# Pointwise convolution in eight blocks, residuals accumulated in PSUM, and a token-major store

**Trace summary.** How to read it: one execution, slowest core, us unless ns; L and a number is a source line. 1 busy time by engine, 2 the same in 40 slices (tenths; PEclk the granted TensorE clock), 3 DMA queues, 4 the chain that set the end, 5 groups by cost and what they waited for, 6 DMA issues and landing times.

```text
span 469.5 us, 5073 instructions; the slowest of 8 cores (461.5 to 469.5 us)
## 1 busy us (share of the span) xinstructions
PE 343.4 (73%) x1733; PEld 114.2 (24%) x1733; DVE 236.9 (50%) x613; ACT 133.9 (29%) x361; POOL 116.3 (25%) x179
## 2 busy tenths in 40 slices
PE   6999788486797795677578768598865287566664
PEld 3434444351121111111101112255633011110110
DVE  1553642835945773378434343349354397434442
ACT  2153442643412141114211111144241424211111
POOL 2221000161334233232323230006104333423200
PEclk9999999978769758777966577889895555955555
DMA  7999999999999999999999999999972999999992
GB/s 192 284 329 339 330 328 326 329 342 316 337 344 305 331 339 343 281 345 339 340 282 336 336 341 296 315 316 341 340 234 87 304 325 342 341 339 343 339 336 120
DMA packets 27403, 145.92 MB, mean 311 GB/s; under 512 B 3184, under 2 KB 3568, under 8 KB 15088
## 3 DMA queue, kind: packets, MB, share of 16 engines
q0 software_dynamic: 14128, 100.67, 65.1%
q1 hardware_dynamic: 13248, 44.92, 29.4%
HBM read 145.44 MB, written 0.13 MB: 310 GB/s over the span
## 4 chain that ended last, share of the span: by engine, by line
DMA 41%; PE 31%; DVE 15%; ACT 7%; issue 5%; POOL 0%; SPq 0%; DVEq 0%; POOLq 0%; ACTq 0%
DMA sb_arena<-uv,sb_idx 40%; PE wide L522 8%; PE bank L627 7%; DVE sb_junk L1206 5%; PE bank L686 2%; PE wide L617 2%; PE bank L688 1%; DVE sb_arena L1441 1%; PE bank L703 1%; DMA sb_ring<-w_in 1%; ACT sb_wv L964 1%; PE bank L500 1%; PE wide L545 1%; DVE sb_arena L359 1%; PE bank L742 1%
## 5 line engine op out<-in xcount | busy, mean ns | idle before, releaser
L1206 DVE SCALAR_TENSOR_TENSOR sb_junk<-wide,sb_arena 128x1024 bf16<-128x1024 f32 x96 | 117.6, 1224 | 140.9 <-DMA sb_arena<-uv,sb_idx 105.3
L627 PE MATMUL bank<-sb_arena,sb_wv 128*64 128x512 f32 (+1 forms) x512 | 127.1, 713 | 81.1 <-ACT sb_wv L964 79.2
L470 POOL DMA_INDIRECT sb_arena<-uv,sb_idx x96 | 92.2, 960 | 251.0 <-PE bank L627 164.6
L617 PE MATMUL wide<-sb_stack,sb_sel 96*128 96x512 bf16 x192 | 80.1, 513 | 6.3 <-issue 6.3
L957 ACT ACTIVATE sb_acts<-sb_dots 128x1 f32<-128x1 f32 x96 | 19.5, 203 | 202.9 <-DVE sb_junk L1206 202.8
L627 PEld LDWEIGHTS bank<-sb_arena,sb_wv 128*64 128x64 f32 (+1 forms) x512 | 21.8, 152 | 148.6 <-ACT sb_wv L964 142.7
L522 PE MATMUL wide<-sb_ring,sb_h_win 128*64 128x256 f32 (+1 forms) x384 | 42.2, 414 | 6.0 <-ACT sb_stack L911 2.3
L617 PEld LDWEIGHTS wide<-sb_stack,sb_sel 96*128 96x128 bf16 x192 | 12.6, 107 | 97.7 <-issue 83.0
L964 ACT ACTIVATE sb_wv<-sb_gate_w,sb_acts 128x4 f32<-128x4 f32 x96 | 28.5, 297 | 3.2
L522 PEld LDWEIGHTS wide<-sb_ring,sb_h_win 128*64 128x64 f32 (+1 forms) x384 | 22.7, 138 | 20.6 <-issue 4.4
L359 POOL TENSOR_TENSOR sb_arena<-sb_arena,sb_consts 128x992 f32<-128x992 f32 x3 | 6.5, 2164 | 39.9 <-DVEq L1446 39.9
(11 more groups left out here) (246 smaller groups left out, 334.2 us busy)
## 6 DMA issues: line engine op xcount, KB each, us to landing
sb_ring<-w_q SPq DMA_DIRECT2D x32, 512.0 KB, 18.6
sb_ring<-pw SPq DMA_DIRECT2D x20, 512.0 KB, 17.9
sb_ring<-w_in SPq DMA_DIRECT2D x8, 512.0 KB, 16.7
sb_ring<-w_out SPq DMA_DIRECT2D x8, 512.0 KB, 20.4
sb_ring<-w_in SPq DMA_DIRECT2D x8, 336.0 KB, 7.9
sb_keys<-keys SPq DMA_DIRECT2D x2, 1024.0 KB, 18.8
sb_ring<-pw POOLq DMA_DIRECT2D x1, 2048.0 KB, 32.0
sb_arena<-uv,sb_idx POOLq DMA_INDIRECT x96, 20.6
```

Source lines behind the costliest of these rows:

```text
L470: pool.indirect_dma_start(uv[n % UV][0:r, :], None, t[f"uv{layer}"], bass.IndirectOffsetOnAxis(ap=idx[0:r, sg, q:q + 1], axis=0)).then_inc ...
L617: a = pe.matmul(wide[n % 2][:, cols], sel[layer][:, col * P:(col + 1) * P], stack[which][:, cols], start=True, stop=True)
L627: a = pe.matmul(bank[0][tile * slots:(tile + 1) * slots, 0:width], wv[:, n % WV, at:at + slots], uv[n % UV][:, D + width * tile:D + width ...
L1206: dve.scalar_tensor_tensor(out=junk[:, :], in0=wide[n % 2][:, :], scalar=1.0, in1=uv[n % UV][:, 0:D], op0=ALU.mult, op1=ALU.mult, accum_ou ...
```

**Timings so far.**

- median of 3 runs: 471.97 us (469.87 to 473.47)
- profiled execution, its own time: 471.31 us
- its span on the slowest core: 469.5 us (all cores 461.5 to 469.5)
- busy: TensorE, VectorE, ScalarE, GpSimd: 343.4, 236.9, 133.9, 116.3 us
- mean granted TensorE clock, core 0: 0.770 of full speed
- chain that ended last, by engine: DMA 41%, TensorE 31%, VectorE 15%, ScalarE 7%, issue 5%
- last layer-0 dot product begins: 300.14 us
- pw1 begins, pw2 begins: 306.95 us, 335.53 us
- first gather of layer 1: 357.87 us

**Computes.**

```python
def conformer_conv(h, w_pw1, b_pw1, w_dw, b_dw, norm_gain, w_pw2, b_pw2):
    z = h @ w_pw1 + b_pw1
    a, g = jnp.split(z, 2, axis=-1)
    z = a * jax.nn.sigmoid(g)
    z = depthwise causal convolution of z, 31 taps, + b_dw
    z = jax.nn.silu(rms_norm(z, norm_gain))
    return z @ w_pw2 + b_pw2

def peer_layer(h, w_q, sub_keys, expert_u, expert_v):
    # per token: 8 heads, 16 best of 16384 experts each, gate = softmax
    act = jax.nn.gelu(einsum('thkd,td->thk', expert_u[idx], h))
    return einsum('thk,thkd->td', gate * act, expert_v[idx])

def reference(x, ...):
    x = x + parallel_gmlp_mla(rms_norm(x, ...), ...)   # layer 0
    x = x + peer_layer(rms_norm(x, ...), ...)
    x = x + conformer_conv(rms_norm(x, ...), ...)      # layer 1
    x = x + peer_layer(rms_norm(x, ...), ...)
    return x
```

**Modification.** pw1 is cut into eight blocks of 128 columns a tile, one chunk of values and its gate each. GpSimd multiplies chunk 7 too, and VectorE gates the odd chunk right behind the product of the even one. The residuals of both expert layers and of pw2 are put into the PSUM bank by products with the identity ahead of the other terms, so that the bank holds the new residual stream; VectorE multiplies the gains straight from PSUM and ScalarE copies the stream to SBUF behind the norm's square root. The last layer's sum is copied out once by VectorE and stored token-major; the host puts it in order. The table for Sqrt is loaded by ScalarE at the end of layer 0, and one run of dummy products is shorter by one. Two pairs of semaphores of the attention are merged, in the same order of waits.

```diff
-WARM_BEHIND = {5: 3, 6: 2}
-POOL_CHUNKS = (1, 3, 5)
+WARM_BEHIND = {5: 2, 6: 2}
+POOL_CHUNKS = (1, 3, 5, 7)
...
-("pw1", 4, SLOT, 256)
+("pw1", 8, SLOT, 128)
...
+        def window_turned():
+            return bank[2][:, :].rearrange("p (c t k) -> p t c k", t=2, k=SLOT)
+        def own_turned():
+            return by_tile(bank[6 + BLOCKS["pw2"][0] % 2], "pw2", OWN)
...
# SyncE, the store
-            sp.wait_ge(S("y_added"), 2)
-            sp.dma_start(t["out"], x_own[:, :, :]).then_inc(S("stored"), 16)
+            sp.wait_ge(S("y_out"), 2)
+            sp.dma_start(t["out"], y_tok[:, 0:D * OWN // P]).then_inc(S("stored"), 16)
...
# TensorE, the expert layers: residual() ahead of the first value(), which no longer starts the bank
+            def residual(x):
+                for tile in range(P // slots):
+                    for c in range(D * slots // P // P):
+                        pe.matmul(bank[0][tile * slots:(tile + 1) * slots, c * P:(c + 1) * P], x[:, tile * (D * slots // P // P) + c, :],
+                                  ident[:, :], start=c == 0, stop=False)
...
-                    value(n, q, step == 0 and m == 0, nxt is None)
+                    if step == 0 and m == 0:
+                        if layer:
+                            pe.wait_ge(S("x_own_new"), 2)
+                        residual((x_own if layer else x_win)[:, :, :])
+                    value(n, q, nxt is None)
...
+            if layer:
+                return
             pe.wait_ge(S("y_out"), layer + 1)
...
# TensorE, the convolution
-            for b in range(1, 4):
-                multiply(pe, "pw1", b, h_win, range(2))
+            for b in range(1, KC):
+                multiply(pe, "pw1", b, h_win, range(3))
                 turn(pe, "pw1", b - 1)
-                multiply(pe, "pw1", b, h_win, range(2, KC))
-            turn(pe, "pw1", 3)
+                multiply(pe, "pw1", b, h_win, range(3, KC))
+            turn(pe, "pw1", KC - 1)
             keep_warm(pe, 4, 0)
+            blk = BLOCKS["pw2"][0]
+            pe.wait_ge(S("block_copied"), blk - 1)
+            pe.wait_ge(S("x_own_new"), 1)
+            for tile in range(4):
+                for c in range(2):
+                    pe.matmul(bank[4 + blk % 2][tile * 32:(tile + 1) * 32, c * P:(c + 1) * P], x_own[:, 2 * tile + c, :], ident[:, :],
+                              start=c == 0, stop=False)
...
-            multiply(pe, "pw2", 0, conv_h, range(KC))
+            multiply(pe, "pw2", 0, conv_h, range(KC), summed=True)
...
# ScalarE, norm of layer 1's experts (the norm of the convolution is written in the same way, with x_win and n2)
-            act_norm(act, g, (x_own if layer else x_win)[:, :, :], slots, (S(f"n{g}_h"), 2))
+            if layer:
+                act.wait_ge(S("n3_h"), 2)
+                act.activation(h_of(sq_win[:, :, 0:OWN]), own_turned(), ACT.Square).then_inc(S("n3_sq"), 1)
+                act.wait_ge(S("n3_ssq"), 1)
+                act.activation(tok_std[:, 3:4], bank[3][:, 67:68], ACT.Sqrt, bias=eps[:, :], scale=1.0 / D).then_inc(S("n3_std"), 1)
+                act.activation(h_of(x_own[:, :, :]), own_turned(), ACT.Copy).then_inc(S("x_own_new"), 1)
...
# ScalarE, end of an expert layer
-            act.wait_ge(S("uv_used"), GROUPS * (STEPS[0] * layer + STEPS[layer]))
-            width = D * slots // P
-            act.activation(y_tok[:, 0:width], bank[0][:, 0:width], ACT.Copy).then_inc(S("y_out"), 1)
+            if layer == 0:
+                act.activation(warm[:, 1:2], warm[:, 0:1], ACT.Sqrt)
+                act.wait_ge(S("uv_used"), GROUPS * STEPS[0])
+                act.activation(y_tok, bank[0][:, :], ACT.Copy).then_inc(S("y_out"), 1)
...
# VectorE, end of an expert layer
-                dve.wait_ge(S("y_turned"), layer + 1)
...
-                    add_half(x, y, half)
-                    if layer == 0:
-                        gained(2, x, half)
-                    else:
-                        dve.sem_inc(S("y_added"), 1)
+                if layer:
+                    dve.wait_ge(S("uv_used"), GROUPS * sum(STEPS))
+                    dve.tensor_copy(y_tok[:, 0:D * OWN // P], bank[0][:, 0:D * OWN // P]).then_inc(S("y_out"), 1)
+                    return
+                dve.wait_ge(S("y_turned"), 1)
+                for half in range(2):
+                    c = slice(4 * half, 4 * half + 4)
+                    dve.tensor_tensor(h_win[:, c, :], window_turned()[:, half], norm_gain[:, 2, c].unsqueeze(2).broadcast_to([P, 4, SLOT]),
+                                      ALU.mult).then_inc(S("n2_h"), 1)
...
# VectorE, the convolution
-            for b in range(4):
-                glu(b)
-                chain(conv_products(dve, 2 * b))
+            for c in range(0, KC, 2):
+                glu(c)
+                chain(conv_products(dve, c))
+                glu(c + 1)
                 dve.sem_inc(S("even_mul"), 1)
-                summed(2 * b)
-                if b:
-                    summed(2 * b - 1)
-            chain(conv_products(dve, 7))
+                summed(c)
+                if c:
+                    summed(c - 1)
             summed(7)
...
-                add_half(x_own[:, :, :], y, half)
-                gained(3, x_own[:, :, :], half)
+                c = slice(4 * half, 4 * half + 4)
+                dve.tensor_tensor(h_of(h_win[:, c, 0:OWN]), own_turned()[:, 2 * half:2 * half + 2],
+                                  h_of(norm_gain[:, 3, c].unsqueeze(2).broadcast_to([P, 4, OWN])), ALU.mult).then_inc(S("n3_h"), 1)
```

More of the change, by code:

```diff
@@ L125 @@
 BLOCKS, _at = {}, 0
-for _name, _n, _slots, _width in (("w_out", 1, SLOT, 512), ("w_q0", 4, SLOT, 256), ("pw1", 4, SLOT, 256), ("pw2", 1, 32, 256),
+for _name, _n, _slots, _width in (("w_out", 1, SLOT, 512), ("w_q0", 4, SLOT, 256), ("pw1", 8, SLOT, 128), ("pw2", 1, 32, 256),
                                   ("w_q1", 2, 32, 256)):
@@ L350, in queries_of, with h_of @@
             return q_heads[:, 0:LISTS * SLOTS[layer]].rearrange("p (l k) -> p l k", k=SLOTS[layer])
+        def window_turned():
+            return bank[2][:, :].rearrange("p (c t k) -> p t c k", t=2, k=SLOT)
+        def own_turned():
+            return by_tile(bank[6 + BLOCKS["pw2"][0] % 2], "pw2", OWN)
+        def h_of(v):
+            return v.rearrange("p (t c) k -> p t c k", c=2)
         def conv_tile(c):
@@ L507, in pe_ssq, with multiply @@
             a.then_inc(S(f"n{g}_ssq"), 1)
-        def multiply(pe, name, b, src, chunks):
+        def multiply(pe, name, b, src, chunks, summed=False):
             at, _, slots, width, span = BLOCKS[name]
@@ L522, in multiply @@
                     a = pe.matmul(bank[4 + blk % 2][tile * slots:(tile + 1) * slots, 0:width], src[:, k, 0:slots],
-                                  slab(name, n)[:, col:col + width], start=k == 0, stop=k == KC - 1)
+                                  slab(name, n)[:, col:col + width], start=k == 0 and not summed, stop=k == KC - 1)
                 if (pos + span) % SLAB == 0:
@@ L619, in broadcast, with value @@
                 a.then_inc(S("h_spread"), 1)
-            def value(n, q, first_one, last_one):
+            def residual(x):
[3 more added lines that the diff above has]
+                                  ident[:, :], start=c == 0, stop=False)
+            def value(n, q, last_one):
                 pe.wait_ge(S("wv_ready"), n + 1)
@@ L627, in value @@
                     a = pe.matmul(bank[0][tile * slots:(tile + 1) * slots, 0:width], wv[:, n % WV, at:at + slots],
-                                  uv[n % UV][:, D + width * tile:D + width * (tile + 1)], start=first_one, stop=last_one)
+                                  uv[n % UV][:, D + width * tile:D + width * (tile + 1)], start=False, stop=last_one)
                 a.then_inc(S("uv_used"), 1)
@@ L673, in pe_peer @@
             a.then_inc(S("y_turned"), 1)
-            if layer == 0:
-                keep_warm(pe, 1, 1)
+            keep_warm(pe, 1, 1)
         @block.tensor
@@ L914, in split @@
                     act.activation(stack[i][0:rows, :], rest[i][0:rows, :], ACT.Copy).then_inc(S(f"part{n}"), 1)
-            act_norm(act, g, (x_own if layer else x_win)[:, :, :], slots, (S(f"n{g}_h"), 2))
+            if layer:
[4 more added lines that the diff above has]
+                act.activation(h_of(x_own[:, :, :]), own_turned(), ACT.Copy).then_inc(S("x_own_new"), 1)
+            else:
+                act_norm(act, g, x_win[:, :, :], slots, (S("n1_h"), 2))
             def block_staged(b):
@@ L1015, in _ @@
                 a.then_inc(S("k_sq"), 1)
[L1017 to L1020, removed]
+            act.wait_ge(S("qk_ss"), 1)
+            act.activation(stat[:, 5, 0:4], stat[:, 4, 0:4], ACT.Sqrt, bias=eps[:, :], scale=1.0 / QK).then_inc(S("qk_std"), 1)
+            act.wait_ge(S("qk_ss"), 2)
+            act.activation(stat[:, 8, :], stat[:, 7, :], ACT.Sqrt, bias=eps[:, :], scale=1.0 / QK).then_inc(S("qk_std"), 1)
             act.wait_ge(S("qT_t"), 1)
```

(55 more changed lines are left out.)

**Estimate beforehand.** Gathers bound most of the kernel, but from layer 0's last value product to layer 1's first gather one chain over the engines sets the time. The savings summed to 5.3 us, giving 466.7 us, range 463.5 to 470.5 us.

**Outcome.** The edit saved 0.56% of the run time.

The changed kernel takes 469.18 us (median of 13 runs, 466.09 to 474.19) against 472.07 us for the kernel before (13 runs beside them). The ratio is 0.9944, 95% interval 0.992 to 0.9968: 2.6 us faster, 1.5 to 3.8 us by the interval. (The medians differ by 2.9 us; the ratio leaves out the slow runs, in which the cores of one die had a lower clock.) The forecast was 5.3 us. The profiled execution took 469.18 us; its spans are 453.8 to 467.4 us, and the page is of core 5.

The account below looks back on a forecast made before the run.

Parts of the forecast that it names:

- pw1's first block: Between layer 0's end and the first product of taps: narrower columns let that product start 2.1 us earlier, the add included.
- the add's 0.5 us: At layer 0's end: the add of 0.42 us ahead of the gains goes, about 0.5 us with its wait.
- The price of the old block: Start of pw1: 28 records of 256 columns take 3.85 us; at 128 columns they should take about 2 us.
- The second residual: At the second residual: 0.3 us saved for the add, less 0.1 us for ScalarE's copy.
- ScalarE's copy behind it: Behind the second residual: ScalarE's copy ahead of a block costs 0.1 us.
- At the end: From the last copy to the store: one copy of about 0.4 us is left, saving 1.5 us.
- VectorE sets the pace: After the first product of taps: VectorE was claimed to set the pace; no size of its own.
- moving chunk 7's product to GpSimd: After the first product of taps: GpSimd's 2.14 us hide behind two sums on VectorE, saving 1.2 us.
- a dummy product: After the first product of taps: one dummy product less, perhaps 0.3 us saved.
- The identity products: On TensorE: the products with the identity were claimed to fall into its idle time, with no cost counted.
- The rival: Ahead of pw2: idle TensorE gets the half clock, some 7 us lost, 473.7 us; slower by over 1% given 0.07.

**Why half of the forecast gain came.**

Some words used below: a product of taps is VectorE's or GpSimd's multiplication of one chunk by the 31 taps of the convolution, and a tap sum its sum; the chain is the line of dependent steps from the copy at layer 0's end to layer 1's first gather, together with the kernel's end; the tail is its stretch from the last tap sum to the square root of the convolution's norm. Figures are means of the 8 cores unless another is named.

**What was right.** The kernel got faster, by 2.6 us of the 5.3 us forecast. The step that pw1's first block, half as wide, lets VectorE begin 2.1 us earlier, the add's 0.5 us included, held in its mechanism: from the copy at layer 0's end to the first product of taps it took 7.53 us in place of 9.77 us, 2.24 us less. That the size fits so well is in part luck. On cores granted the full clock the step is worth 1.9 us (9.14 to 7.25 us). The price of the old block, 3.85 us for 28 records, had been read on a core granted 0.83 of the clock, and is 3.24 us at the full clock; and 8 records in 0.66 us make 2.3 us for 28, not the 2 us written, where 1.75 us were measured at the full clock. The second residual gave 0.4 us between the square root and the first query product (forecast 0.3 us). The 0.1 us forecast as the cost of ScalarE's copy behind it doesn't show: where neither late weights nor the clock interfered, the stretch to the first gather took 16.95 us before and after. At the end, one copy in place of copy, transposition and two adds gave 1.53 us (forecast 1.5 us).

**What was wrong, and the main cause.** The step that failed is that VectorE sets the pace from its first product of taps on, and with it the 1.2 us for moving chunk 7's product to GpSimd and the 0.3 us for a dummy product. In the changed kernel TensorE ends last there: its blocks of pw1 set the pace, and its queue of dummy products and sums of squares sets the tail. The cut of pw1 with all that hangs on it was forecast to bring 1.6 us at its start, 1.2 us and 0.3 us, 3.1 us together. With pw1 put back in four blocks, and the rest of the change kept, the chain from pw1's first product to the norm's square root took 25.38 us, against 24.84 us in eight blocks: 0.5 us is what the cut brought, and 0.2 us on the cores at the full clock. It won 1.55 us at its first block (6.93 to 5.38 us) and gave 1.0 us back behind it, where 1.5 us more were to be won. So the outcome is 1.5 us from the store, about 1 us from the two residuals, and half a microsecond from the cut that was to bring most; the 0.4 us that are left of the chain's 3.4 us lie mostly in the tail, which took 0.85 us on the cores at the full clock and up to 2.8 us on the others in the kernel before. Of the 2.5 us that the cut fell short, 2.4 us are accounted for in three parts:

- TensorE's pace, 0.60 us. With half of the products of pw1's blocks 1 to 7 left out, the stretch from the first product of taps to the last sum fell from 17.72 to 17.12 us. A block of 32 records of 128 columns takes 1.90 us and its transposition 0.26 us, 2.16 us; two of them take 4.32 us, where in the chain of before one block of 256 columns took 3.60 us and its two transpositions 0.38 us, 3.98 us. A pair of chunks costs TensorE more than VectorE, 4.32 us against 4.16 to 4.20 us (with half of the products left out), and in the changed kernel VectorE waited 0.87 us in all for gates that TensorE had only just turned. Halving the columns didn't halve a record: 59.4 ns (1.90 us / 32) against 112.5 ns, which leaves 6.3 ns that don't depend on the columns (2 x 59.4 - 112.5). The Trainium skill, "TensorE: Matmul & The Clock Gate", section "Wait — 56ns, not 53.3ns?", puts a fixed cost of about 2.5 ns on each warm matmul; by that the trace agrees in kind, with a larger figure for these records.
- VectorE's own work, about 0.9 us (17.12 us with TensorE out of the way, against 17.39 - 1.2 = 16.19 us forecast). Gating each chunk in a step of its own makes a pair take 4.16 to 4.20 us on most cores, where it took 4.03 us: some 0.4 us over the three later pairs. And VectorE's second product of taps met GpSimd's: 1.81 us with half of pw1's products left out, 1.48 us in the changed kernel, 1.33 us in the kernel before, 1.19 us alone. This split is read from the traces and was not isolated.
- The tail, 0.87 us. With one dummy product in place of two behind the last sums of squares, the stretch from the last tap sum to the root fell from 1.74 to 0.87 us on every core. In the changed kernel TensorE's queue (dummy products, residual, sums of squares) ran without a pause from the last transposition to the root, so that an earlier last sum found it occupied. That is why the move of chunk 7's product to GpSimd, worth 1.24 us at the last sum when it was undone alone, was worth 0.35 us at the root. One dummy product less, forecast to bring 0.3 us, could bring nothing on a core at the full clock: in the kernel before the tail took 0.85 us there, as little as in any run.

The first and the third part have one cause, that TensorE is late. With half of pw1's products left out, and every dummy product kept, the four cores that held the full clock took 0.85 us for the tail too. The profile of the kernel before had a sign of it: on core 0, whose rows the forecast was read from, the chain left VectorE ahead of its last product and went on through six records of dummy products, 2.72 us at about half the clock.

The identity products were said to fall into idle time of TensorE. Those of pw2 did not: 0.59 us of them stand in the chain behind the dummy products. Whether they cost time is not shown, as no run left them out, and the sums of squares behind them waited for ScalarE's first square until about the same moment.

**The rival.** That TensorE would idle ahead of pw2 and be granted the half clock there did not come about: from 310 to 346 us core 5 was granted 1.00, and pw2's 64 records took 3.66 us on all eight cores, as before. The mechanism is real, only not there: with the four dummy products behind pw1 left out TensorE paused 1.54 us, the clock fell to 0.61 to 0.70 of full speed on the core that was read, and the tail took 4.40 us.

**What stays open.** The chain is 3.4 us shorter and the time 2.6 us, with an interval of 1.5 to 3.8 us; the difference needs no cause. From cores at the full clock and without late weights the chain is 2.6 us shorter as well, but no run shows that the rest of the 3.4 us, mostly granted clock, didn't reach the end. On a slower chip, where the kernel before took 478.56 us, the stretch from layer 1's first query product to its first gather took 17.9 to 18.5 us with half of pw1's products, with chunk 7 back on VectorE and with four blocks, and 16.96 us without the dummy products behind pw1, where the chain came 2.7 us later. There TensorE waits for the query weights, and some of what the chain gains may go into that wait. The changed kernel shows it on two cores in its first trace too, cores 2 and 3, with 18.3 and 18.2 us. The timeline of core 2, TensorE alone:

```profile
343.70 0.64 PE L534 MATMUL wide<-sb_ring,sb_h_win 128*32 128x256 f32 x8 [1.19 <-DMA sb_ring<-w_q]
344.27 0.44 PE L557 MATMUL wide<-sb_ident,sb_block_out 128*128 128x128 f32 x2
```

The transposition that the chain needs stands in TensorE's queue behind a product whose weights come 1.19 us late. The kernel before was not traced on the slower chip, so how much of the gain goes there is not known.

**What to carry to other kernels.**

When a stage is cut finer so that the next engine can start sooner, add up the pace of every engine in it again, with the fixed part of each smaller step: here a pair of chunks went from 3.98 to 4.32 us on TensorE and from 4.03 to about 4.2 us on VectorE, which turned the bound over. A saving at an engine that ends last is worth only the distance to the queue that ends second: look for what stands in order in that queue, dummy work included, before it is counted. Dummy products that hold a clock are a cost as soon as work on the chain stands behind them in the queue; shorten them where the engine is busy anyway, and keep them where their absence makes it pause. And a price is read at the clock it will be paid at: the same 28 records took 3.85 us on one core and 3.24 us on another of one trace.

**What the hardware showed that I had not expected.**

A product of VectorE that begins while GpSimd is in its own product ends a fixed time after GpSimd's end: 1.04 us in the kernel before (317.94 and 318.98 us), 1.06 us in the changed one (319.04 and 320.10 us), 1.06 us with half of pw1's products (319.49 and 320.55 us). It was 1.04 to 1.06 us on all cores of all eight traces. The sums, which read one operand from SBUF, kept their 1.1 to 1.2 us beside the same product of GpSimd. It looks like waiting, not like sharing. The Trainium skill, "GPSIMD Engine Reference", section "8. Key points", says that GpSimd shares its SBUF interfaces with VectorE and contends with VectorE instructions that have two SBUF inputs; the traces agree, with 0.14 to 0.62 us a product.

The stretch from the last tap sum to the norm's root varied from 0.85 us, on cores granted 1.00, to 2.8 us, on a core granted 0.50, in the kernel before, and was 1.7 us on every core after: TensorE, without a pause now, was granted 1.00 on all of them.
